# Two-block kernel: the second mixers' branch sums on VectorE, earlier splits and bounds, dummy products at the start, another order at three norms

### What does this kernel compute?

```python
# first block: lower bounds of the forget gates, one softmax over the two layers
lb_soft = softmax(lower_bounds, axis=0); lb_all = cumsum(lb_soft, axis=0) - lb_soft[0]
x = x + hybrid_mixer(rms_norm(x, norm_mix[l]), ..., lb_all[l])     # l = 0, 1
x = x + (swiglu if l == 0 else moe_swiglu)(rms_norm(x, norm_ffn[l]))
# router of layer 1: 8 experts, the two best of each row
logits = h @ router_w; top_vals, top_idx = top_k(logits, 2); top_w = softmax(top_vals)
...
x = rms_norm(x, final_norm)
# second block, two layers: ffn, mixing sublayer, ffn
branches = (gmlp(uv), pool(pz), sparse_attention(...), conv(cz))   # four, 256 wide
y = gates[0] * (branches[0] @ w_branch[0])
for n in 1, 2, 3:
    y = y + gates[n] * (branches[n] @ w_branch[n])                 # 256 x 1024
return y @ w_out
```

### What was edited?

The branch sums of the second mixers move from GpSimd to VectorE. The branches use PSUM banks 0, 1, 4, 5 (even) and 2, 3, 6, 7 (odd); the first two branch inputs are split after the first half of the last wide slab, and the first branch waits for an earlier evacuation. The lower bounds are computed at the start (layer 0) and between the two halves of the dense feed-forward (layer 1); the diagonals stay where they were. TensorE runs 5 products of ones with ones ahead of the first turned tile and 5 behind it, and at the start ScalarE and VectorE split the first tile of activations ahead of the two first weight slabs. At the router's norm, tile 1's addition stands between the splits of tile 0, ScalarE squares tile 0 in the place of a weight split, and VectorE multiplies tile 0 by the gains ahead of the logits. The last expert's output is split in two halves, and the load of ScalarE's root table stands ahead of the branch that the overflow flag decides.

```diff
-ENTRY.update({f"x{l}m.y": (f"x{l}m.Ym", (4, 5, 0, 1), (2, 3, 0, 1), 8) for l in range(2)})
+ENTRY.update({f"x{l}m.y": (f"x{l}m.Ym", (0, 1, 2, 3), (0, 1, 2, 3), 8) for l in range(2)})
...
-        self.hi()
-        self.early = 0 if tag == "m0.n" else 1
+        if tag == "e.n":
+            act.activation(k.XN[:, 0, :], k.X[:, 0, :], ACT.Square, accum_out=k.ss[:, 0:1]).then_inc(*k.up("act_step"))
+        else:
+            self.hi(LEAD if tag == "m0.n" else 1)
+            self.early = 0 if tag == "m0.n" else 1
...
-        for t in range(NT):
+        for t in range(1 if tag == "e.n" else 0, NT):
...
+    def exp_bounds(self, T):
+        act, k = self.eng, self.k
+        act.wait_ge(*k.at(T + "lbe"))
+        act.activation(k.lb_e, k.lb_e, ACT.Exp).then_inc(*k.up("act_step", T + "lbx"))
     def hi_pair(self):
...
+        self.exp_bounds("m1.")
     def gathered(self, T, e, c):
...
-            act.activation(k.YH[:], flat(k.ps[:, 4:6, :]), ACT.Copy, scale=k.gslot).then_inc(*k.up("act_split", f"{U}.yh"))
+            if e < NE - 1:
+                act.activation(k.YH[:], flat(k.ps[:, 4:6, :]), ACT.Copy, scale=k.gslot).then_inc(*k.up("act_split", f"{U}.yh"))
+                continue
+            for h in range(2):
+                part = slice(h * CW, (h + 1) * CW)
+                act.activation(k.YH[:, part], k.ps[:, 4 + h, :], ACT.Copy, scale=k.gslot).then_inc(*k.up("act_split", f"{U}.yh{h}"))
...
     def moe(self):
...
+        self.hi()
+        self.early = 1
...
+        self.root_table()
...
-        main()
-        act.wait_ge(*k.at(T + "o"))
-        act.activation(QT[:], ps[:, 6, :].rearrange("p (c t) -> p c t", c=2), ACT.Copy).then_inc(*k.up("act_evac", T + "aout"))
+        self.hi()
...
+            if n == 0:
+                act.wait_ge(*k.at(T + "w11.h0"))
+            if n == 2:
+                self.wide_group(T, 11)
+                act.wait_ge(*k.at(T + "o"))
+                act.activation(QT[:], ps[:, 6, :].rearrange("p (c t) -> p c t", c=2), ACT.Copy).then_inc(*k.up("act_evac", T + "aout"))
...
-            if n == 0:
-                act.wait_ge(*k.at(T + "w11.mm"))
...
     def program(self):
...
+        self.exp_bounds("m0.")
...
-        self.hi()
...
+        if tag == "e.n":
+            self.rest_tile(tag, 0, gain, (0, 1))
+            self.finish(1)
+            self.rest_tile(tag, 0, gain, (2, 3))
+            self.rest_tile(tag, 1, gain)
+            self.lo(self.owed)
+            self.owed, self.finish = 0, None
+            return
...
-        added = tag in ("f0n", "m1.n", "e.n")
+        added = tag in ("f0n", "m1.n")
...
-    def lower_bounds(self, T, l):
+    def bounds(self, T, l):
...
-        diag = k.E1[:].rearrange("p t l c -> p (t l) c")
...
+    def lower_bounds(self, T, l):
+        dve, k = self.eng, self.k
+        diag = k.E1[:].rearrange("p t l c -> p (t l) c")
...
-            dve.wait_ge(*k.at(f"{U}.yh"))
-            dve.scalar_tensor_tensor(out=k.YL[:], in0=flat(k.ps[:, 4:6, :]), scalar=k.gslot, in1=k.YH[:], op0=ALU.mult, op1=ALU.subtract).then_inc(*k.up("dve_split", f"{U}.yl"))
+            if e < NE - 1:
+                dve.wait_ge(*k.at(f"{U}.yh"))
+                dve.scalar_tensor_tensor(out=k.YL[:], in0=flat(k.ps[:, 4:6, :]), scalar=k.gslot, in1=k.YH[:], op0=ALU.mult, op1=ALU.subtract).then_inc(*k.up("dve_split", f"{U}.yl"))
+                continue
+            for h in range(2):
+                part = slice(h * CW, (h + 1) * CW)
+                dve.wait_ge(*k.at(f"{U}.yh{h}"))
+                dve.scalar_tensor_tensor(out=k.YL[:, part], in0=k.ps[:, 4 + h, :], scalar=k.gslot, in1=k.YH[:, part], op0=ALU.mult,
+                                         op1=ALU.subtract).then_inc(*k.up("dve_split", f"{U}.yl{h}"))
...
+        dve.wait_ge(*k.at("e.n.rms"))
+        self.step(dve.reciprocal(rs, rs), "e.n.rs")
+        dve.wait_ge(*k.at("e.gb"))
+        dve.scalar_tensor_tensor(out=k.XN[:, 0, :], in0=k.X[:, 0, :], scalar=rs[:, 0:1], in1=k.GB[:], op0=ALU.mult, op1=ALU.mult).then_inc(*k.up("dve_step"))
...
-        dve.wait_ge(*k.at("e.n.rms"))
-        self.step(dve.reciprocal(rs, rs), "e.n.rs")
...
-        dve.wait_ge(*k.at("e.gb"))
-        for t in range(NT):
-            x = dve.scalar_tensor_tensor(out=k.XN[:, t, :], in0=k.X[:, t, :], scalar=rs[:, t:t + 1], in1=k.GB[:], op0=ALU.mult, op1=ALU.mult)
-        x.then_inc(*k.up("dve_step", "e.xn"))
+        dve.scalar_tensor_tensor(out=k.XN[:, 1, :], in0=k.X[:, 1, :], scalar=rs[:, 1:2], in1=k.GB[:], op0=ALU.mult, op1=ALU.mult).then_inc(*k.up("dve_step", "e.xn"))
...
     def gated(self, T, n, t, ready, into, event):
...
-        bank, gate = 4 * (n % 2) + 2 * t, 4 + 2 * (3, 0, 1, 2)[n]
+        bank, gate = 2 * (n % 2) + 4 * t, 4 + 2 * (3, 0, 1, 2)[n]
...
-    def merged(self, T, t, Y, TM):
-        dve, k = self.eng, self.k
-        dve.wait_ge(*k.at(f"{T}y3{t}"))
-        dve.wait_ge(*k.at(f"{T}Y2{t}"))
+    def merged(self, T, n, t, Y, rows):
+        dve, k = self.eng, self.k
+        dve.wait_ge(*k.now("dve_step"))
...
-            dve.tensor_tensor(Y[:, t, h], Y[:, t, h], TM[:, t, h], ALU.add).then_inc(*k.up("dve_step", f"{T}Ym{t}{h}"))
+            dve.tensor_tensor(Y[:, t, h], Y[:, t, h], rows[:, t, h], ALU.add).then_inc(*k.up("dve_step", f"{T}Ym{t}{h}" if n == 3 else None))
+        if n < 3:
+            dve.wait_ge(*k.now("dve_step"))
     def mixer2(self, l):
...
+        for t in range(NT):
+            self.merged(T, 1, t, Y, TM)
...
-        dve.wait_ge(*k.at(f"{T}Y10"))
+        self.merged(T, 2, 0, Y, TN)
...
-        self.merged(T, 0, Y, TM)
+        self.merged(T, 3, 0, Y, TM)
...
+        self.merged(T, 2, 1, Y, TN)
...
-        dve.wait_ge(*k.at(f"{T}Y11"))
...
-        self.merged(T, 1, Y, TM)
+        self.merged(T, 3, 1, Y, TM)
...
-        self.lo()
-        self.owed = 1
+        dve.wait_ge(*k.at("pcols"))
+        self.bounds("m0.", 0)
+        self.owed = LEAD
...
+    def warm(self, n, bank):
+        pe, k = self.eng, self.k
+        moving = k.ones1[:].rearrange("p (o c) -> p o c", o=1).broadcast_to([P, CW // P, P])
+        for _ in range(n):
+            pe.matmul(k.ps[:, bank, :], k.ones1[:], moving, start=True, stop=True)
     def norm_tile(self, tag, t):
...
+            pe.wait_ge(*k.at("ones1"))
+            self.warm(5, 1)
...
+            self.warm(5, 1)
...
     def scatter(self, T, e, t):
...
-        pe.wait_ge(*k.at(f"{T}.e{e}.yl"))
...
+            if e == NE - 1:
+                pe.wait_ge(*k.at(f"{T}.e{e}.yl{h}"))
+            elif h == 0:
+                pe.wait_ge(*k.at(f"{T}.e{e}.yl"))
...
-            self.slab(self.columns(half, 2 * (n % 2), k.XH, k.XL), f"{T}w{n}.mm" if half else None)
+            self.slab(self.columns(half, 2 * (n % 2), k.XH, k.XL), f"{T}w{n}.mm" if half else f"{T}w{n}.h0" if n == 11 else None)
...
         def branch(n):
-            banks = ((0, 1), (2, 3)) if n % 2 == 0 else ((4, 5), (6, 7))
+            banks = ((0, 1), (4, 5)) if n % 2 == 0 else ((2, 3), (6, 7))
...
-        pe.wait_ge(*k.at(T + "z11"))
+        pe.wait_ge(*k.at(T + "z10"))
...
+        pe.wait_ge(*k.at(T + "z11"))
...
-        Y, TM, TN = self.branch_rows(k)
-        for n, rows in ((1, TM), (2, TN)):
-            for t in range(NT):
-                pool.wait_ge(*k.at(f"{T}y{n}{t}" if n == 2 or t == 0 else f"{T}y1"))
-                if n == 2:
-                    pool.wait_ge(*k.at(f"{T}Y1{t}"))
-                pool.tensor_tensor(Y[:, t], Y[:, t], rows[:, t], ALU.add).then_inc(*k.up("pool_step", f"{T}Y{n}{t}"))
```

More of the change, by code:

```diff
@@ L490, in mixer1 @@
         self.norm_in(T + "n", lambda i: k.pcols[:, l * LCOLS + i:l * LCOLS + i + 1])
-        act.wait_ge(*k.at(T + "lbe"))
-        act.activation(k.lb_e, k.lb_e, ACT.Exp).then_inc(*k.up("act_step", T + "lbx"))
         for n in range(6):
@@ L653, in moe @@
             act.wait_ge(*k.at("x2.end_dve"))
-        self.root_table()
         for t in range(NT):
@@ L858, in turned, with rest_tile @@
                                      op1=ALU.subtract).then_inc(*k.up("dve_split", f"{tag}{b}.l"))
-    def rest_tile(self, tag, t, gain):
+    def rest_tile(self, tag, t, gain, pairs=range(KT // 2)):
         dve, k = self.eng, self.k
         banks = ENTRY[tag][1 + t]
-        for p in range(KT // 2):
+        for p in pairs:
             dve.wait_ge(*k.at(f"{tag}.h{t}{p}"))
@@ L1138, in ffn1 @@
         self.up("f0", NT, "f0n")
+        self.bounds("m1.", 1)
         self.down("f0", NT)
```

### Where does the old version spend its time?

The page is one execution under the profiler, slowest core; times in us unless marked ns, Lnnn a source line. Parts: engine busy times, 40 slices in busy tenths (PEclk is TensorE's granted clock), DMA queues, the critical chain, the costliest instruction groups (busy, mean ns, idle before and its releaser), DMA issues.

```text
span 2909.4 us, 34464 instructions
## 1 busy us (share of the span) xinstructions
PE 2828.0 (97%) x13288; PEld 2332.3 (80%) x13288; DVE 2060.4 (71%) x3003; ACT 1704.4 (59%) x2378; POOL 58.4 (2%) x63
## 2 busy tenths in 40 slices
PE   8999999999998999999999989999999999989999
PEld 6888888788886888888888868877788888877787
DVE  5677755657767889889988955588665555787654
ACT  6555544555566777777777754465454544655543
POOL 1000000000001000000000000000100000001000
PEclk9999999999998999999999999999999999999999
DMA  6434555544356999999999955554455655544553
GB/s 236 158 131 136 177 185 186 170 160 137 129 191 250 358 357 356 346 348 354 355 344 353 355 192 186 187 184 144 145 189 183 200 186 186 186 145 150 180 184 116
DMA packets 173979, 633.65 MB, mean 218 GB/s; under 512 B 19584, under 2 KB 19584, under 8 KB 173808
## 3 DMA queue, kind: packets, MB, share of 16 engines
q1 hardware_dynamic: 171072, 621.88, 61.9%
q0 software_dynamic: 2736, 9.49, 0.9%
HBM read 629.20 MB, written 2.10 MB: 217 GB/s over the span
## 4 chain that ended last, share of the span: by engine, by line
PE 86%; DVE 8%; ACT 3%; issue 1%; DMA 1%; POOL 1%; SPq 0%; DVEq 0%; ACTq 0%; POOLq 0%
PE ps L1529 26%; PE ps L1531 26%; PE ps L1530 26%; DVE wlo L838 3%; PE ps L1705 2%; DVE CA L1371 2%; PE ps L1789 1%; PE ps L1840 1%; ACT whi L335 1%; DVE XL L867 1%; DMA raw<-in_W 1%; PE ps L1691 1%; PE ps L1692 1%; ACT XH L357 0%; POOL XN L2205 0%
## 5 line engine op out<-in xcount | busy, mean ns | idle before, releaser
L838 DVE TENSOR_TENSOR wlo<-raw,whi 128x1024 fp32r<-128x1024 f32 x1182 | 1395.9, 1230 | 419.7 <-ACT whi L335 413.1
L335 ACT ACTIVATE whi<-raw 128x1024 fp32r<-128x1024 f32 x1182 | 1187.8, 1058 | 497.0 <-PE ps L1531 485.9
L1529 PE MATMUL ps<-whi,XH 128*128 128x512 f32 (+1 forms) x2064 | 820.1, 397 | 33.3 <-DVE wlo L838 18.6
L1531 PE MATMUL ps<-whi,XL 128*128 128x512 f32 (+1 forms) x2064 | 804.9, 390 | 0.0
L1530 PE MATMUL ps<-wlo,XH 128*128 128x512 f32 (+1 forms) x2064 | 804.7, 390 | 0.0
L1529 PEld LDWEIGHTS ps<-whi,XH 128*128 128x128 f32 x2064 | 390.1, 189 | 124.9 <-DVE wlo L838 24.4
L1531 PEld LDWEIGHTS ps<-whi,XL 128*128 128x128 f32 x2064 | 390.0, 189 | 82.6
L1530 PEld LDWEIGHTS ps<-wlo,XH 128*128 128x128 f32 x2064 | 390.6, 189 | 76.1 <-issue 0.5
L1529 PE MATMUL ps<-whi,XEH 128*128 128x512 f32 x704 | 281.7, 400 | 1.7 <-DVE XEL L1155 1.4
L1531 PE MATMUL ps<-whi,XEL 128*128 128x512 f32 x704 | 275.9, 392 | 0.0
L1530 PE MATMUL ps<-wlo,XEH 128*128 128x512 f32 x704 | 274.6, 390 | 0.0
(11 more groups left out here) (366 smaller groups left out, 2658.5 us busy)
## 6 DMA issues: line engine op xcount, KB each, us to landing
raw<-in_W SPq DMA_DIRECT2D x1182, 512.0 KB, 4.9
GP<-in_ffn_post_g POOLq DMA_DIRECT2D x4, 512.0 KB, 4.1
X<-in_x SPq DMA_DIRECT2D x4, 256.0 KB, 5.4
skew<-RB POOLq DMA_DIRECT2D x4, 256.0 KB, 3.3
RB<-skew POOLq DMA_DIRECT2D x8, 128.0 KB, 6.1
GP<-in_mix_post_g POOLq DMA_DIRECT2D x2, 512.0 KB, 3.8
out<-X SPq DMA_DIRECT2D x2, 512.0 KB, 2.6
mload<-in_cum_sums POOLq DMA_DIRECT2D x1, 768.0 KB, 7.2
```

The lines of the kernel that those rows point to most:

```text
L335: act.activation(k.whi[:, slot, part], k.raw[:, at, part], ACT.Copy).then_inc(*k.up("act_hi"))
L838: dve.tensor_tensor(k.wlo[:, at, part], k.raw[:, at, part], k.whi[:, slot, part], ALU.subtract).then_inc(*k.up("dve_lo"))
L1529: pe.matmul(ps, xh, k.whi[:, slot, cols], start=first, stop=False)
L1531: return pe.matmul(ps, xl, k.whi[:, slot, cols], start=False, stop=last)
```

### How long did it take before?

| What | Value |
| --- | --- |
| time, median of 3 runs | 2910.93 us (2909.3 to 2912.74) |
| the profiled execution | 2911.08 us, its span 2909.4 us |
| TensorE busy | 2828.0 us (97%) |
| VectorE, ScalarE, GpSimd busy | 2060.4, 1704.4, 58.4 us |
| TensorE's mean granted clock | 0.991 of full |
| TensorE's waits at the start | 5.4 us for the column constants, 5.1 for the first split, 2.3 for the diagonals |
| TensorE's waits at the router's joint | 1.8 us for the sum of tile 1, 1.8 and 3.4 for low parts and the chosen experts, 1.4 for the gather's positions |
| one row of 128x1024 times the gains, at the router | 2.48 us for both tiles |
| TensorE's waits behind the experts | 2.5 us for the last low part, 6.7 us for the final norm |

### Faster or slower?

About level: a run takes 0.38% less time than it did.

The changed kernel takes 2901.18 us (median of 6 runs, 2898.44 to 2902.78) against 2911.74 us before (6 runs, 2909.3 to 2913.93). The ratio is 0.9962, its 95% interval 0.9952 to 0.9973: about 10.6 us less. The span of the profiled execution fell from 2909.4 to 2899.3 us.

The account below looks back on a forecast made before the run. TensorE, busy for 97% of the span, was taken to set the end. Gains of 6 (second mixers), 4 (lower bounds), 1.6 (start), 3 (router) and 0.6 us (behind the experts) were summed to 15 us: 2896 us, range 2886 to 2906.

Parts of the forecast that it names:

- Second mixers: Second mixers of both layers: shorter TensorE waits and some clock returned, some 3 us per mixer, 6 us in all.
- Both parts: Second mixers: the 1.9 us split wait returns whole, and about half of the 3.0 us wait for the branch sum.
- Lower bounds: Layers 0 and 1: TensorE's two waits for the diagonals, 4.1 us, should vanish, bringing 4 us.
- Start: Kernel start: dummies speed twelve products, 2.4 us; first real product about 0.8 us later; net 1.6 us.
- Router's joint: At the router: half the gain rows leave the path (1.2 us), tile 1's addition and squares come sooner; 3 us.
- Behind the experts: Joint behind the experts: output halves bring 0.6 us; the earlier table load brings nothing.
- The rival: VectorE's sums delay weight splits, 5 us lost per mixer; new waits at start and router; 2917 us, no separate chance.

### Why was the prediction right in sum and wrong in two of its steps?

The forecast was 2896 us (2886 to 2906), 15 us less; measured were 2901.18 us, 10.6 us less. The main cause of the gain is the second mixers: with their part alone the old kernel took 2906.13 us against 2911.77, 5.6 of the 10.6 us. Next come layer 1's lower bounds, computed earlier: with them alone put back, the changed kernel took 2903.73 us, 2.55 more. The remaining 2.4 us (10.6 - 5.6 - 2.55) were not isolated; the executions of one kernel lie up to 9.5 us apart (2900.41 to 2909.89 with the mixers' part alone), and the median of the kernel before moved by 0.6 us between two sets of runs (2911.77 and 2911.18), so differences of medians this small carry little. The sum held in part because the range was 20 us wide: two steps, forecast at 6.9 us together, brought 0.3 us and no gain that the runs show.

*Second mixers, 6 us forecast, 5.6 measured.* Both parts had the forecast sign. The wait of 1.9 us for the first branch's low part is gone in each mixer, since its split starts behind the first half of the last wide slab. The sums on VectorE brought less than thought: about half of a 3.0 us wait was to go, and it fell to 2.5. With the sums alone given back to GpSimd the kernel took 2903.01 us, 1.8 more, and in the profiled executions 1.5 us of that arose at a place that the sums do not touch; so the earlier split, with the new banks, is the larger part: 5.6 less 1.8 leaves 3.8 us, as much as the two waits of 1.9. VectorE was spared 3.5 us of contention but paid two sums, 2.69 us together, ahead of the same weight split. The lower clock behind the wait for the sum, some of which was to go, went in one mixer (granted clock 0.50 before, 1.00 after) and came in the other (1.00 before, 0.66 after).

*Lower bounds, 4 us forecast.* Both waits went. Layer 1's 1.9 us were worth 2.55. In the two traces they were worth 3.8, as in that execution of the kernel before the eight products behind the wait also took 5.40 us in place of 3.60. Layer 0's 2.3 us were paid for at the start.

*Start, 1.6 us forecast besides layer 0's 2.3: this step failed.* With the whole start put back, layer 0's bounds among it, the kernel took 2901.47 us: 0.3 us where 3.9 were forecast. Two terms were mis-sized. The first is the delay of the first real product, forecast at 0.8 us and 3.86 in the trace: the forecast gave the early bounds no cost there. The bounds first mean that VectorE waits for the constants until 7.47 us, and that ScalarE makes two table loads of 1.28 us and the exponential before its first split at 10.86; the weights queue behind that split, at 12.86 in place of 8.29 us. What the bounds and the order of the splits cost apart was not run; in the trace the tile was turned by 9.66 us, so ScalarE's loads account for about 1.2 us. The constants also landed 6.1 us after their issue in this execution and 4.1 in that of the kernel before, and the new start waits for them. That is a part of the delay and not the whole: in the run with the router's weight split moved, which has the same start, they landed after 4.9 us, and the first real product came at 15.23 us, still 2.7 later than in the kernel before. The second term is the dummies, which were to spare twelve products the lower clock, 2.4 us; with them alone taken out, the kernel took 2901.93 us, 0.75 more. With them the step between the dummies' records fell from 0.86 to 0.43 us at 7.3 us, but TensorE stood idle from 13.95 to 16.41 us, and only the first five products kept steps of 0.23 to 0.33 us; from the sixth on the step was 0.42 or 0.43 us. In two other runs with the same start, that with the sums given back and that with the router's weight split moved, the first seven products behind the idle time took 0.63 us or more.

*Router's joint, 3 us forecast: this step failed.* By the starts of the same products in the two traces, the changed kernel was 3.67 us ahead at the joint's beginning, 3.40 at the gather and 2.20 at the first expert's first slab. Ahead of the copy of the logits' table it had gained, to 5.83 us; the copy then took 2.6 us of that. Half of the product with the gains did leave the path behind the chosen experts, but only 0.2 us of TensorE's wait went with it (1.4 to 1.2 us for the gather's positions, where 1.2 us less were forecast). That half and an owed weight split of 2.35 us, which had run in the shadow of ScalarE's split, now stood ahead of the copy that TensorE waits for: 0.5 us of wait became 3.3. With that split alone moved behind the router the wait was 1.8 us; in the time (2903.48 us, 2898.03 to 2904.64) no gain shows. The addition of tile 1, put between the splits of tile 0, held the turned tile back: TensorE's wait there grew from 1.8 to 2.5 us, as it needs tile 0's last split too. Behind the joint, the gather's products took 0.42 us each for 5.3 us in place of 2.9 before they were back at 0.28, which took the last 1.2 us in these two executions.

*Behind the experts, 0.6 us forecast, about 0.9 in the trace (3.28 to 4.23 ahead).* The split of the last expert's output in halves shortened the wait for the last low part from 2.5 to 1.6 us. That the earlier table load would bring nothing was too kind: ScalarE then loaded three tables in place of one, and VectorE's idle time in front of the final norm went from 4.36 to 5.29 us; the lead was 5.13 us at the last product ahead of that norm and 4.23 behind the wait. It was not run by itself, so what the two new loads cost is read from the traces only.

The rival was that VectorE with all sums delays the weight splits and each mixer loses 5 us, while moved splits open new waits at start and router. Its second half came: the first real product began 3.86 us later, and the wait for the copy at the router grew from 0.5 to 3.3 us. Its first half did not: over the second block TensorE waited 16.6 us for the weights' low parts before and 17.4 after, as one split per mixer had 3.5 us to give back.

### What carries over to other kernels?

Work taken out of a wait must not be put in front of another one: list what stands ahead of each product that an engine waits for, on every engine, before and after a reorder, and count table loads with it. Splitting an input as soon as its first half is free can be worth more than moving an addition to a faster engine. A product that waits for weights gains little from a warm TensorE if idle time follows the warming: here ten dummy products, forecast at 2.4 us, were worth 0.75.

### What did the runs show of the hardware that was not expected?

Whether a wait of 2 to 3 us costs clock differs from one place and execution to the next. Before, behind a wait of 3.0 us, the granted clock was 0.50 over 4 us (1.2 GHz) in the second mixer of layer 0 and 1.00 over 4 us (2.4 GHz) in that of layer 1; after, behind 2.45 us, it was 1.00 in the first and 0.66 in the other. Behind a wait of 1.9 us the same eight passes took 5.40 us in one execution and 3.70 in another; without the wait they took 3.60. So a removed wait was worth its length and sometimes about 2 us more.

The first constants, one transfer of 49 KB issued by GpSimd, landed 4.1 us after their issue in the profiled execution of the kernel before, 6.1 in that of the changed one, and between 4.6 and 6.3 in six others. With the new start, where the bounds wait for them, the first real product followed: it began at 15.23 us where they landed after 4.9 us, and at 16.41 to 16.64 us where they landed after 6.1 to 6.3. By the next turned tile little of that was left (20.52 us in the first case, 20.71 us in the changed kernel). With the old start it followed the first weights and not the constants: it began at 11.91, 12.55 and 13.13 us where the weights' rounding began at 7.28, 8.29 and 8.86 us, and the constants landed after 4.6, 4.1 and 6.2 us.
